# The last tile's rows stored on the weight queue, a bf16 first list, fewer readerless products, and a first gate product that waits chunk by chunk

## The edit

- The last tile's rows (tile 3) are stored to `h_rows` by SyncE's queue, behind the gate matrix of expert 2 and ahead of its up matrix, and no longer by GpSimd. Those who need the rows wait for `h_last` too; the matrix that waited for all tiles' stores now waits for those of the other tiles alone.
- `first_hot` is bf16, and its product is made with token numbers in bf16, split in two parts (number in the tile, and 128 times the tile less an offset), in two matmuls a tile.
- The readerless products (each count is two instructions in the profile): 20 to 13 ahead of the counts, 4 new ones ahead of the list product, 20 to 18 ahead of the turning, 6 to 1 behind it.
- ScalarE starts its copies when four of the eight transposes are done, and the first gate product waits for each chunk by itself.
- The semaphores of the overflow blocks are merged (those hunks are left out below).

```diff
@@ -70,7 +70,7 @@
 LENT = 8
 LAST_LENT = 24
 BUSY_TURN, BUSY_ROUTER, BUSY_GATES = 5, 6, 14
-BUSY_COUNTS, BUSY_ROWS, BUSY_COPIES = 20, (20, 20), 6
+BUSY_COUNTS, BUSY_LIST, BUSY_ROWS, BUSY_COPIES = 13, 4, (18, 18), 1
 BUSY_FIRST, BUSY_SECOND = 9, 8
 BUSY_TAIL = 10, 18
 
@@ -448,7 +448,7 @@
         place_i = at(25184 + 3 * NE, 20).bitcast(I32)
         rank = at(25184 + 4 * NE, NE)
 
-        first_hot = at(M0, 10 * CAP).rearrange("p (t e s) -> p t e s", e=2, s=CAP)
+        first_hot = at(M0, 5 * CAP).bitcast(BF16).rearrange("p (t e s) -> p t e s", e=2, s=CAP)
         first_at = at(M0 + 6460, 10).rearrange("p (t e) -> p t e", e=2)
         slot_of = at(M0 + 3092, 10).rearrange("p (t k) -> p t k", k=2)
         place = at(M0 + 3072, 10 * 2)
@@ -461,6 +461,8 @@
         block_no = at(R0 + 15104, NBLK)
         assign_no = at(R0 + 15160, 10)
         part_no = at(R0 + 15170, 1)
+        asked_mark = at(R0 + 15171, 1)
+        token_no = at(R0 + 15172, 5).bitcast(BF16).rearrange("p (t i) -> p t i", i=2)
         ovf = at(RT + 1250, NOVER + 1)
 
         prow = at(R0, P)
@@ -524,6 +526,7 @@
         pg_in, pg_exp, onehot_ready, tok_ready = (sem(n) for n in ("pg_in", "pg_exp", "onehot_ready", "tok_ready"))
         order_ready, above_ready = sem("order_ready"), sem("above_ready")
         first_spread, first_listed, table_made = sem("first_spread"), sem("first_listed"), sem("table_made")
+        h_last, first_turned, first_half = sem("h_last"), sem("first_turned"), sem("first_half")
         xe_landed = [sem(f"xe_landed{i}") for i in range(2)]
         xt_done, xet_copied, xet_half = sem("xt_done"), sem("xet_copied"), sem("xet_half")
         gu_ready, tanh_ready, hs_ready, tg_ready, hb_ready, y_ready, yo_ready = (
@@ -535,7 +538,7 @@
         gate_diags, summed_tile, bank_stats, row_scaled = (sem(n) for n in ("gate_diags", "summed_tile", "bank_stats", "row_scaled"))
         row_done = [sem(f"row_done{t}") for t in range(NT)]
 
-        ov = [{n: sem(f"over_{n}{l}") for n in ("w", "x", "xt", "xc", "g", "t", "z", "hs", "tg", "h", "y", "yo", "out")}
+        ov = [{n: sem(f"over_{n}{l}") for n in ("w", "x", "turn", "xc", "product", "t", "vec", "yo", "out")}
               for l in range(2)]
         out_sent = sem("out_sent")
         weights_summed, tokens_summed = sem("weights_summed"), sem("tokens_summed")
@@ -814,8 +817,11 @@
                     if turn < first + SLABS and SLOT[turn] == RING + 1:
                         done(sp, f"router{l}_3")
                     if turn < first + SLABS and SLOT[turn] == RING + 2:
-                        sp.wait_ge(h_out, 16 * (5 if l == 0 else 9))
+                        sp.wait_ge(h_out, 16 * (4 if l == 0 else 7))
                     sp.dma_start(expert_slab(turn, w), expert_source(l, chosen[at_], w)).then_inc(slab_landed[SLOT[turn]], 16)
+                    if (at_, w) == (2, 0):
+                        sp.wait_ge(normed, 2 * LN[(2 + 2 * l, 3)] + 2)
+                        sp.dma_start(h_d[l][3 * P:4 * P, :], X[:, 3, :]).then_inc(h_last, 16)
 
                 if l == 0:
                     for turn in range(first + 3 * NE, first + 3 * NE + 2):
...
@@ -1454,8 +1460,10 @@
                 for t in tiles:
                     product(b0[:, NE * t:NE * (t + 1)], [(before[:], ohb[:, t, :])] + [(ones_h[:], ohb[:, s, :]) for s in range(t)])
                 end(product(b0[:, 160:192], [(ones_h[:], ohb[:, s, :]) for s in tiles]))
+                keep_busy(b1, BUSY_LIST)
                 pe.wait_ge(first_spread, l + 1)
-                product(b1[:, 0:1], [(first_hot[0:rows_of(t), t, :, :], assign_no[0:rows_of(t), 2 * t:2 * t + 1]) for t in tiles])\
+                pe.wait_ge(numbers_set, 10)
+                product(b1[:, 0:1], [(first_hot[0:rows_of(t), t, :, :], token_no[0:rows_of(t), t, i:i + 1]) for t in tiles for i in range(2)])\
                     .then_inc(first_listed, 1)
                 pe.wait_ge(above_ready, l + 1)
                 b0, _ = begin(f"order{l}")
@@ -1471,15 +1479,28 @@
                     ins = pe.matmul(table_bank(), row_hot[i][0:r, :], block_hot[0:r, i, :], start=False, stop=i == n - 1)
                 ins.then_inc(table_made, 1)
 
-            def turn_rows(rows, n):
+            def turn_rows(rows, n, half=None):
                 for c in range(DC):
                     o = P * (c % 4)
                     ins = pe.transpose(ps[:, c // 4, o:o + n], rows[0:n, c:D:DC], ident[0:n, 0:n])
+                    if half and c == DC // 2 - 1:
+                        ins.then_inc(half, 1)
                 return ins
 
-            def wide(w, j, rows_t, bank_):
+            def first_rows_wait(l, k):
+
+                if k < DC // 2 - 1:
+                    pe.wait_ge(first_half, 3 * l + k + 1)
+                elif k == DC // 2 - 1:
+                    pe.wait_ge(xet_copied, NPR * l + 1)
+                else:
+                    pe.wait_ge(xet_half, 4 * l + k - 3)
+
+            def wide(w, j, rows_t, bank_, before_k=None):
 
                 for k in range(DC):
+                    if before_k:
+                        before_k(k)
                     for i in range(2):
                         ins = pe.matmul(ps[CAP * i:CAP * (i + 1), bank_, 256 * j:256 * (j + 1)], rows_t[:, k, :],
                                         w[:, k, 256 * i:256 * (i + 1)], start=k == 0, stop=k == DC - 1)
@@ -1504,7 +1525,7 @@
                 pe.wait_ge(xe_landed[J % 2], 16 * (J // 2 + 1))
                 if J:
                     pe.wait_ge(xet_copied, J)
-                turn_rows(xe[J % 2], pair_rows(j)).then_inc(xt_done, 1)
+                turn_rows(xe[J % 2], pair_rows(j), first_turned if j == 0 else None).then_inc(xt_done, 1)
 
             def block_in(l, n, between=None):
 
@@ -1512,13 +1533,12 @@
                 tg, tu = (TURN[("expert", l, (BLOCKS[n][0], w))] for w in range(2))
                 J = NPR * l + n // 2
                 rows_t = xeT[J % 2][:, :, CAP * (n % 2):CAP * (n % 2 + 1)]
-                pe.wait_ge(xet_copied, J + 1)
-                if n == 0:
-                    pe.wait_ge(xet_half, l + 1)
+                if n:
+                    pe.wait_ge(xet_copied, J + 1)
                 if B >= 2:
                     pe.wait_ge(hs_ready, B - 1)
                 landed(pe, tg)
-                wide(expert_slab(tg, 0), 0, rows_t, 2 + B % 2).then_inc(gate_done, 1)
+                wide(expert_slab(tg, 0), 0, rows_t, 2 + B % 2, None if n else lambda k: first_rows_wait(l, k)).then_inc(gate_done, 1)
                 if between:
                     between()
                 landed(pe, tu)
...
@@ -1999,14 +2019,19 @@
 
             def xet_copy(l, j):
                 J, n = NPR * l + j, pair_rows(j)
-                act.wait_ge(xt_done, J + 1)
+                if j:
+                    act.wait_ge(xt_done, J + 1)
+                else:
+                    act.wait_ge(first_turned, l + 1)
                 if J >= 2:
                     act.wait_ge(gu_ready, NBS * l + max(0, 2 * j - 2))
                 last = DC // 2 if j == 0 else DC
                 for c in range(last):
                     ins = act.activation(xeT[J % 2][:, c, 0:n], turned_pair(n)[:, c, :], ACT.Identity, scale=row_cols[:, l, 0, c:c + 1],
                                          bias=row_cols[:, l, 1, c:c + 1])
-                    if c < last - 1:
+                    if c < last - 1 and j == 0:
+                        ins.then_inc(first_half, 1)
+                    elif c < last - 1:
                         mark(ins)
                 ins.then_inc(xet_copied, 1)
 
...
@@ -2679,7 +2704,7 @@
                 c = b[:, 0:NE * nt].rearrange("p (t n) -> p t n", n=NE)
                 load = b[:, 160:192]
                 A, T_ = elm[:, 0:nt, :], tq[:, 0:nt, :]
-                vec.wait_ge(numbers_set, 9)
+                vec.wait_ge(numbers_set, 10)
                 step(vec.scalar_tensor_tensor(first_at[:, 0:nt, :], c[:, :, 0:2], 1.0, ohb[:, 0:nt, 0:2], ALU.add, ALU.mult))
                 vec.scalar_tensor_tensor(first_hot[:, 0:nt], spread(first_at[:, 0:nt, :], 3, CAP), -1.0,
                                          spread(column_no.rearrange("p (e s) -> p e s", s=CAP), 1, nt), ALU.add, ALU.is_equal)\
@@ -2696,8 +2721,7 @@
                 vec.tensor_scalar(above[0:NE], key[0:NE], cnt[0:NE, 1, 0:1], None, ALU.is_lt).then_inc(above_ready, 1)
 
                 vec.wait_ge(first_listed, l + 1)
-                vec.tensor_scalar(pair_tok[:, 0:1], ps[:, bank(name) + 1, 0:1], float(EMPTY), 0.5, ALU.add, ALU.mult)\
-                   .then_inc(tok_ready, 1)
+                vec.tensor_scalar(pair_tok[:, 0:1], ps[:, bank(name) + 1, 0:1], float(EMPTY // 2), None, ALU.add).then_inc(tok_ready, 1)
 
                 done(vec, f"order{l}")
                 free(vec.tensor_copy(rank, job_bank(f"order{l}", NE)), f"order{l}")
...
@@ -2805,7 +2829,8 @@
             def alpha(l, t):
 
                 r, x = rows_of(t), X[0:rows_of(t), t, :]
```

(41 more changed lines are left out.)

## What the kernel has to compute

```python
def hierarchical_moe(h, w_group, b_group, w_expert, b_expert, w_gate, w_up, w_down):
    ...
    gates = pg * jax.nn.softmax(vals, axis=-1)
    eid = g[:, None] * EXPERTS_PER_GROUP + loc
    ...
    def expert_block(args):
        xb, e = args
        hb = jax.nn.silu(xb @ w_gate[e]) * (xb @ w_up[e])
        return hb @ w_down[e]

    ys = lax.map(expert_block, (xs, block_expert)).reshape(P, D)
    y = jnp.zeros((T + 1, D), x2.dtype).at[slot_tok].add(ys * slot_gate[:, None].astype(ys.dtype))
    return y[:T].reshape(Bsz, S, D)

def second_block(...):
    ...
    for i in range(DEPTH):
        ...
        h = layer_norm(ALPHA * h + mixed, ln_g[i, 0], ln_b[i, 0])
        ffn = hierarchical_moe(h, ...)
        h = layer_norm(ALPHA * h + ffn, ln_g[i, 1], ln_b[i, 1])
    return h[:, N_META:]
```

## The kernel as it stood

| | |
|---|---|
| device time, median of 3 runs | 2234.77 us (2233.96 to 2241.41) |
| the profiled execution's own time | 2237.0 us |
| its span | 2234.9 us |
| TensorE busy | 2107.8 us, 94% of the span |
| DMA | 546.03 MB, mean 244 GB/s; 414 to 426 GB/s in most slices of the experts |
| chain that ended last | PE 75%, DMA 17%, DVE 4%, ACT 2% |
| first list product (TensorE), layer 0 / 1 | 1.67 / 1.05 us |
| eight transposes of the first pair start at, layer 0 / 1 | 982.39 / 1721.33 us |
| from the first of them to the first gate product, layer 0 / 1 | 2.66 / 2.74 us |
| first gate product ends at (chain), layer 0 / 1 | 988.72 / 1727.74 us |
| DMA share from 985 to 990 us, and from 1725 to 1730 us | 0.23 and 0.33 |

### Its profile

How to read it: one execution, slowest core, us unless ns; L and a number is a source line. 1 busy time by engine, 2 the same in 40 slices (tenths; PEclk the granted TensorE clock), 3 DMA queues, 4 the chain that set the end, 5 groups by cost and what they waited for, 6 DMA issues and landing times.

```text
span 2234.9 us, 29707 instructions
## 1 busy us (share of the span) xinstructions
PE 2107.8 (94%) x12022; PEld 1246.6 (56%) x12022; DVE 801.2 (36%) x1742; ACT 534.8 (24%) x1229; POOL 253.5 (11%) x267
## 2 busy tenths in 40 slices
PE   7999999999999999999998999969999999899996
PEld 3446654534445587475554555558866555455553
DVE  2144426433555589552110110167745211101013
ACT  1123211133663155112121112130001221121112
POOL 0000000310101310201111111001200111111102
PEclk9999999999999999999999999989999999999998
DMA  9415253322012122269999999981144999999994
GB/s 359 153 40 183 79 179 125 113 76 76 1 41 78 75 81 80 91 267 414 424 423 424 422 423 418 403 296 65 56 181 192 406 426 422 424 422 424 423 416 171
DMA packets 101252, 546.03 MB, mean 244 GB/s; under 512 B 13436, under 2 KB 27569, under 8 KB 67170
## 3 DMA queue, kind: packets, MB, share of 16 engines
q1 hardware_dynamic: 82016, 506.22, 56.1%
q0 software_dynamic: 18592, 37.46, 4.8%
q10 hardware_dynamic: 498, 0.35, 0.1%
HBM read 538.88 MB, written 28.94 MB: 254 GB/s over the span
## 4 chain that ended last, share of the span: by engine, by line
PE 75%; DMA 17%; DVE 4%; ACT 2%; issue 1%; POOL 0%; SPq 0%; DVEq 0%; ACTq 0%; POOLq 0%
PE ps L885 25%; PE ps L1484 16%; PE ps L984 10%; PE ps L1497 9%; DMA arena<-in_moe_w_down_dram 8%; DMA ring<-in_moe_w_down_dram 6%; PE ps L1319 3%; PE ps L1333 2%; PE ps L1149 1%; DMA ring<-in_sc_w_in_dram 1%; PE ps L891 1%; PE ps L1477 1%; PE ps L1286 1%; PE ps L1490 1%; DMA ring<-in_ada_w_dram 1%
## 5 line engine op out<-in xcount | busy, mean ns | idle before, releaser
L1484 PE MATMUL ps<-ring,arena 128*64 128x256 f32 x4160 | 465.9, 381 | 2.4 <-DMA ring<-in_moe_w_up_dram 1.9
L885 PE MATMUL ps<-arena,ring 128*128 128x512 f32 (+8 forms) x1440 | 421.4, 450 | 10.6 <-DVE arena L2634 2.2
L1484 PEld LDWEIGHTS ps<-ring,arena 128*64 128x64 f32 x4160 | 294.2, 137 | 151.4 <-DMA ring<-in_moe_w_up_dram 3.2
L885 PEld LDWEIGHTS ps<-arena,ring 128*128 128x128 f32 x1440 | 255.5, 191 | 164.5 <-issue 136.0
L984 PE MATMUL ps<-ring,arena 128*128 128x512 f32 x528 | 231.9, 595 | 1.1 <-DVE arena L2916 0.9
L2767 DVE SCALAR_TENSOR_TENSOR arena<-arena,ps 128x256 f32<-128x256 f32 x78 | 32.9, 421 | 539.9 <-ACT arena L2017 539.9
L1497 PE MATMUL ps<-arena 128*64 128x512 f32 x784 | 182.0, 608 | 20.8 <-DMA arena<-in_moe_w_down_dram 20.8
L3132 POOL DMA_INDIRECT assignment_rows<-arena x78 | 82.4, 1057 | 781.1 <-ACT arena L2023 754.1
L984 PEld LDWEIGHTS ps<-ring,arena 128*128 128x128 f32 x528 | 98.5, 190 | 120.8 <-issue 118.9
L2017 ACT ACTIVATE arena<-ps 128x256 f32<-128x256 f32 x78 | 29.9, 383 | 449.6 <-PE ps L1484 449.6
L2007 ACT ACTIVATE arena<-ps,arena 128x128 f32<-128x128 f32 (+1 forms) x312 | 112.3, 465 | 50.4 <-PE ps L1477 50.4
(11 more groups left out here) (381 smaller groups left out, 2164.4 us busy)
## 6 DMA issues: line engine op xcount, KB each, us to landing
ring<-in_moe_w_up_dram SPq DMA_DIRECT2D x62, 2048.0 KB, 27.3
ring<-in_moe_w_gate_dram SPq DMA_DIRECT2D x45, 2048.0 KB, 25.3
arena<-in_moe_w_down_dram SPq DMA_DIRECT2D x40, 2048.0 KB, 29.4
ring<-in_moe_w_down_dram SPq DMA_DIRECT2D x24, 2048.0 KB, 29.0
arena<-in_moe_w_gate_dram SPq DMA_DIRECT2D x19, 2048.0 KB, 25.7
ring<-in_ada_w_dram SPq DMA_DIRECT2D x12, 2048.0 KB, 10.9
ring<-in_a_w_in_dram SPq DMA_DIRECT2D x12, 1536.0 KB, 14.2
ring<-in_sc_w_in_dram SPq DMA_DIRECT2D x6, 2048.0 KB, 21.4
```

The source lines that it names most:

```text
L885: ins = pe.matmul(dst, w, m, start=i == 0, stop=i == len(pairs) - 1)
L1484: ins = pe.matmul(ps[CAP * i:CAP * (i + 1), bank_, 256 * j:256 * (j + 1)], rows_t[:, k, :], w[:, k, 256 * i:256 * (i + 1)], start=k == 0, ...
```

## Forecast, written ahead of the run

It took the weight stream, restarted when the first gate product ends, to carry gains to the end: 5.4 us first layer plus 3.2 us second, 8.6 us, less about 1 us, giving 2227.0 us, range 2222.5 to 2232.0.

## On the chip

Change in run time: +0.38%.

| | before | changed |
|---|---|---|
| device time, median of 6 runs | 2234.16 us | 2242.7 us (2240.18 to 2247.67) |
| ratio | | 1.0038, 95% interval 1.0023 to 1.0052 |
| the profiled execution's own time | 2237.0 us | 2247.67 us |
| its span | 2234.9 us | 2245.9 us |

What follows compares the result with a forecast made beforehand.

Steps and rivals of the forecast that it cites:

- The step that failed: First gather: keeps the second layer's 4.12 us, lands near 978.2 in the first layer, where turning starts 4.1 us sooner.
- The list path: First layer: counts about 1.25 us sooner, list product about 1.0 us shorter; second layer: 1.15 and 0.5 us.
- The store: Second layer: last tile's store on the weight queue, behind one matrix, landed by 1710, so the list then counts.
- The chunk waits: First gate product of each layer begins about 1.35 us after turning starts, not 2.7: 1.35 us a layer.
- The prediction's way to the slower side: Fewer readerless products drop the clock to 1.2 GHz in both layers, 4.8 us each, about 2241 us; slower 0.06.
- The weight stream: After both layers' gains: about 1 us off the 8.6 us sum, as the stream may not restart by the full amount.

## Review

### Why the prediction failed

Times into the stage count from the request for the third expert's gate matrix, in each of the two layers; the stage ends when the first gate product is done and the tenth matrix is asked for. Behind that gate matrix the queue carries the third expert's up matrix, the second expert's down matrix (the third queued one) and, once the order of experts is known, the fourth expert's gate matrix.

**The cause.** The kernel became slower (2242.7 us against 2234.16, ratio 1.0038) because the first gather, 128 indexed rows issued by GpSimd, now shares the DMA engines with matrices from start to end. With two matrices held back, so that the queue ran empty, it took 3.5 and 3.6 us; in the kernel before it took 3.5 and 4.1 us, and landed as the third queued matrix did, because the fourth expert's gate matrix was asked for so late (18.1 and 17.1 us into the stage) that a short gap lay between the two (in the first layer the DMA engines fell from 418 to 90 GB/s for a microsecond). What that matrix waits for last is the order of experts, which the change brought forward, and with it the request, to 16.4 and 15.9 us. The gap closed, and the gather took 9.8 and 10.4 us. Cutting nothing but the readerless products ahead of the counts from 20 to 13 in the kernel before, which brings that request to 16.6 and 15.9 us, gave gathers of 9.0 and 10.3 us and a ratio of 1.0054. Holding that one matrix back in the changed kernel until the rows are in gave 6.1 and 6.4 us and a ratio of 1.0012, where the change had 1.0038; of the 6.9 us that the change added to the two stages it left none (27.2 and 27.5 us against 29.2 and 26.7 before).

**The step that failed.** The prediction took 4.12 us, the length of one gather in the profile before, as that gather's cost and moved its landing forward with its issue, so that TensorE would start to turn the rows 4.1 us sooner in the first layer and 1.9 us sooner in the second. It started 1.7 and 4.6 us later. The gather took 9.8 and 10.4 us, and the prediction had no term for the fourth expert's gate matrix, which the same change asks for 1.7 and 1.2 us sooner. The 4.12 us was measured where the matrix queue happened to run dry. Landings at 20.1 and 20.0 us into the stage before, at 20.7 twice with the fourth expert's gate matrix held, and at 20.8 and 20.9 with the store alone moved, for issues anywhere from 14.3 to 16.6 us, show that the issue did not set the landing. Later gathers in the same profile before, among streaming matrices, mostly took around 10 us (median 10.4 us over the six issued from 955 to 1060 us, the quick first one among them; the second took 5.0), which was the warning.

**The list path was right, and worth nothing.** Fewer readerless products ahead of the counts and a bf16 list were to bring the list of rows sooner. The gather was forecast to be issued 2.2 and 1.9 us sooner, and was by 2.0 and 1.6. The bf16 list product took 0.48 and 0.35 us for 1.67 and 1.05. The counts started as soon as the one-hots were there. None of that reached the end, as the rows did not land before the third queued matrix did in any kernel that had asked for it; they landed sooner (18.1 and 17.9 us) only where it was held back.

**The store was right, and nearly harmless.** The last tile's rows, stored on the weight queue, landed 9.5 and 10.0 us into the stage, well before the gather needed it; the prediction put it at about 9. Moved alone, it gave a ratio of 1.0009 (0.9996 to 1.0022), and the second layer's stage was 0.8 us longer.

**The chunk waits were right in size and hidden.** The first gate product was to wait for each turned chunk by itself, with fewer readerless products ahead of it; the forecast was 1.35 us a layer. With the clock kept up by more readerless products ahead of the turning, from the first transpose to the end of the gate product took 4.9 us instead of 6.3, so 1.4. In the changed kernel the same way took 6.7 and 6.6 us, since it ran partly at 1.2 GHz.

**The clock.** The prediction's way to the slower side had the right direction and, near 2241 us, almost the right time, but a wrong mechanism, so that its time came near was luck. It had the clock fall for want of readerless products, at about 4.8 us a layer. In fact the 36 instructions of them ahead of the turning ran at 2.4 GHz in both layers (4.29 us), and the clock fell in the 6.5 and 7.2 us that TensorE then waited for rows. Filling that wait shortened the stage by 1.9 and 2.1 us, 1.7 us a layer of it from the first transpose to the end of the gate product, and the kernel was still slower than before (1.0027, 1.0016 to 1.0038).

**The weight stream.** About 1 us was taken off for a stream that may not restart by the full gain. Where two matrices were held back to let the rows in, far more was swallowed: the stage was 8.3 us shorter in sum and the kernel no faster (0.9997, 0.9983 to 1.0012), as the stretches behind the two stages were 3.3 and 3.5 us longer. What a stage as short would give with the matrices in time, no run shows.

The sum goes: 2.0 and 4.9 us longer stages, 6.9 together, against a measured 8.5 us (5.1 to 11.6 by the interval). Of the profiles' difference of 11.0 us, 4.1 lie ahead of the first layer's stage, where TensorE's work is the same; a profile of the changed kernel with the fourth expert's gate matrix held came to that point 0.6 us sooner than the kernel before. What makes that point vary was not settled.

### What to carry to other kernels

A transfer's length in a profile is a cost only if the same transfers are in flight after the change. Before moving a small gather forward, look at what the DMA engines carry from its issue to its landing, and whether the change also brings the next large transfer forward; compare its landing with those of its neighbours, as a landing that coincides with another's may be set by that one. And ask of a large request that comes forward whether its data is needed sooner: here the fourth expert's gate matrix landed at 25.4 and 25.9 us into the stage, before at 25.7 and 25.2, and only the small gather paid.

### What the runs showed of the hardware

The small indexed gather was slow beside a full weight queue, though it moves little. By queue, from 1718 to 1734 us of the changed kernel (packets, MB, share of 16 engines; q1 carries the matrices, q0 the gather):

```profile
DMA packets 648, 5.49 MB, mean 343 GB/s; under 512 B 161, under 2 KB 161, under 8 KB 192
## 3 DMA queue, kind: packets, MB, share of 16 engines
q1 hardware_dynamic: 502, 5.34, 79.0%
q0 software_dynamic: 144, 0.13, 2.3%
```

The gather is 144 packets and 0.13 MB, as only some 31 of its 128 slots hold a row (the packets between 2 and 8 KB), and the matrices move in packets of about 10.6 KB (5.34 MB in 502). Its share of the engines' time is 2.3%, and it takes 10.4 us instead of 3.6: what it spends is waiting, not bytes. Where it waits shows in the same table for three stretches of the first layer, from 978.25 (its issue) to 981.85, to 983, and to 987.75 us:

```profile
q1 hardware_dynamic: 188, 1.53, 100.5%
...
q1 hardware_dynamic: 44, 0.39, 84.7%
q0 software_dynamic: 119, 0.12, 32.6%
...
q1 hardware_dynamic: 123, 1.79, 88.0%
q0 software_dynamic: 25, 0.01, 0.7%
```

No packet of the gather moved in the first 3.6 us, then 119 in 1.15 us, and the last 25 took 4.7 us more. With two matrices held, the first packet moved 1.7 us after the issue and all were through 1.5 us later. With the fourth gate matrix alone held, the first layer's gather again waited 3.8 us for its first packet, but all were through 1.7 us later. Counted from the third gate matrix's request, the first packet moved at 18.2 us in the changed kernel, at 18.3 in the kernel before and at 18.4 with the fourth gate matrix held, though the gather was issued at 14.6, 16.6 and 14.6. So the time of the first packet went with the third queued matrix, which was nearly through by then, and not with the issue, and the late last packets came only with the fourth gate matrix beside them. Why a gather waits like that for its first packet, no run here settled.

An estimate of what taking turns costs: with 9 packets for each of 16 engines, and a matrix packet of 10.6 KB in between at about 26 GB/s an engine (420 GB/s by 16), 9 times 0.4 us, 3.7 us. The packets come spread out like that in the first layer of the kernel before with 13 readerless products ahead of the counts (144 packets in 4.4 us), but not in the changed kernel, where most went in 1.15 us.

The Trainium skill, "DMA: Bandwidth & Descriptors", section "Queues, rings and completion order", says that each DMA engine goes round the queues that have work and changes over only at the end of a packet. The trace agrees in direction: 3.5 and 3.6 us with the weight queue empty, 9.8 and 10.4 us with it full. One such turn is 0.4 us by the estimate above, and the first packet waited 3.6 us, so more than turns was at work.

The Trainium skill, "DMA: Bandwidth & Descriptors", section "Anatomy of one DMA — SWDGE (gpsimd) path", fits a transfer issued by GpSimd with 2.0 us and its bytes at 436 GB/s, which would be an estimated 2.3 us for 0.13 MB. The shortest gather measured here, its packets moving with no matrix packet beside them, took 3.5 us; the measurement decides.
